# A macaron block on eight cores: nine units of the first FFN in three parts of the contraction, and one GLU unit moved ahead of the convolution

## The chip, the cores and the metric

The kernel runs on the 8 NeuronCores of one Trainium2 chip. Each core takes 1024 of the 8192 positions (2 sequences of 4096) and 32 positions ahead of them as a halo, so T = 1056 columns; no core waits for another. The metric is device time in microseconds of the slowest core. TensorE is called PE, VectorE DVE, ScalarE ACT, GpSimd POOL, SyncE SP.

## What is computed

The reference, cut to what matters here:

```python
ada = (silu(c) @ w_ada + b_ada).reshape(bsz, 3, 3, D)      # shift, scale, gate
n = modulate(rms_norm(h, g_ffn1), ada[:, 0, 0], ada[:, 0, 1])
h = h + 0.5 * ada[:, 0, 2] * swiglu(n, w1_in, w1_out)      # first FFN
n = modulate(rms_norm(h, g_mix), ada[:, 1, 0], ada[:, 1, 1])
proj = n @ w_in
a = a_cols * sigmoid(g_cols)                               # GLU
a = silu(layer_norm(conv31(a) + conv_b)) @ w_a_out + b_a_out
b = (mean_pool(v) - v) @ w_b_group ...                     # windows 2, 4, 8, 16
h = h + ada[:, 1, 2] * ((gate_a * a + gate_b * b) @ w_out)
n = modulate(rms_norm(h, g_ffn2), ada[:, 2, 0], ada[:, 2, 1])
h = h + 0.5 * ada[:, 2, 2] * swiglu(n, w2_in, w2_out)      # second FFN
return rms_norm(h, g_final)
```

with D = 2048, an FFN width of 5632, and swiglu(n) = (silu(n @ w_h) * (n @ w_u)) @ w_out.

## The kernel before, in words

Activations lie transposed: features on the 128 partitions, positions along the columns. hT (fp32, 16 chunks of T columns) holds x and later h, nT (bf16) the normed and modulated input, U is a scratch space, and ring holds ten slots of 128 x 2048 bf16 into which all weights are loaded. Weights are fp32 in memory; each fill is a DMA that POOL issues (line 308) and that casts to bf16, so a slot of 0.52 MB is 1.05 MB read. Slots are handed out in turn, and a fill waits until the slot's last readers are done. A list of operations per engine is written out in program order; each engine runs its list strictly in order, and waits are worked out from the ranges that operations read and write (lines 61 to 106). SP's DMAs are a list of the same kind.

**Start.** SP loads the small parameters, x in four DMAs and then cb, c repeated on all partitions (line 328). ACT squares x, DVE sums, a ones-matmul on PE gives the mean, and rs is its inverse root. Shift and scale of the first FFN come from PE: 32 tiles of w_ada, each 16 matmuls of one column against silu(c) (ada_mm, line 356, into PSUM bank 7), two tiles for each of the 16 chunks, in slots 0 to 7. After each pair DVE adds the biases and rms_apply (line 415) writes chunk kc of nT with one DVE product and one ACT pass.

**Head of the first FFN** (ffn1_head, line 859). Unit 0, that is hidden block 0: its two weight tiles (h and u half) stay in slots 8 and 9, and for each kc the six matmuls (three column blocks of 352, two halves) go in as soon as chunk kc of nT is there. Then ACT makes Silu of cb (line 877), which the scale and gate rows below need.

**Units and output.** The 44 units run in the blocks 0 to 15, 16 to 31 and 32 to 43 (ffn, line 478). A unit is two fills and 96 matmuls of 352 columns, in six groups of 16 (column block, then half), each in a PSUM bank of its own; ACT makes Silu of the h bank, DVE multiplies it by the u bank into the unit's row of Bp in U (ffn_evict, line 458). After each block 16 output chunks add their part to hT (ffn_out_mm, line 467).

**Scale and gate rows.** The other 112 x 128 modulation columns are made on DVE beside the matmuls: a fill of w_adaD and one multiply with a running sum per row (ada_item_dve, line 371). tick() (line 339) emits the next one; two ticks stand ahead of every unit and one ahead of every output chunk. The first 16 give the gate that the first output needs, the first 64 all that the mixer's norm needs.

**Mixer** (line 568). The step list in line 716 gives its order: P is one pooling unit (64 matmuls on PE, sums on DVE), G one GLU unit (as an FFN unit), C one convolution unit: 36 matmuls of 256 columns. GLU units 0 to 2 come ahead of the list. A convolution works on data in four phases; the move into them is 16 small DMAs of SP (to_phase, line 576), units 0 to 2 in one move, and 3 to 7 each after its G. DVE builds the weights of unit c + 1 after unit c (build_w). After the list the layer norm runs on DVE and ACT, under gate matmuls of d = 0 and 1; from_phase (line 583) moves the result back, its last part in eight DMAs of POOL (line 786). For d = 2 and on (line 792) the fills of two gate tiles and one joint tile of w_a_out and w_b are emitted at the top of each d, behind those eight on POOL. SP then reloads h from memory (line 548).

The second FFN and the final norm follow; the change does not touch them.

Of the kernel before, what the change touches and what calls it, by code (L numbers as in the profile page):

```python
# [49 lines left out]
UW = 12544  # L50

# [90 lines left out]
def build_nc():  # L142
# [20 lines left out]
    with es:  # L163
# [30 lines left out]
        for i in range(KC):  # L194
            dma_sems[("sp", i)] = sem("sem_sp%d" % i)
            dma_sems[("rl", i)] = sem("sem_rl%d" % i)
        for i in range(8):
            dma_sems[("xi", i)] = sem("sem_xi%d" % i)
            dma_sems[("zo", i)] = sem("sem_zo%d" % i)
            dma_sems[("zp", i)] = sem("sem_zp%d" % i)  # L200
# [114 lines left out]
        def slot_r(s):  # L315
            return (("ring", s), 0, SLOT_E * 2)
# [11 lines left out]
        S.add("sp", lambda e: e.dma_start(out=tmpflat, in_=cbc), writes=[Btmp.rr(0, 4)], dma="cb")  # L328
# [23 lines left out]
        def ada_fill(kc):  # L352
            s = (2 * kc) % 8
            return (fill_kc(w_ada[2 * kc], s), fill_kc(w_ada[2 * kc + 1], s + 1))

        def ada_mm(kc, slots):
            for i, sl in enumerate(slots):
                col = 16 * i + kc
                sv = slot_view(sl, KC, P)
                for kk in range(KC):  # L360
                    st = ada_first[0]
                    ada_first[0] = False
                    op_mm(psum[ADA_BANK][:, col:col + 1], sv[:, kk, :], scb[:, kk:kk + 1], st, kk == KC - 1,
                          reads=[slot_r(sl), ("scb", 0, 1)], writes=[psr(ADA_BANK)], skip=True)
            for c0 in (kc, 16 + kc):
                op_tt(adaT[:, c0:c0 + 1], psum[ADA_BANK][:, c0:c0 + 1], pp[:, C_BADA + c0:C_BADA + c0 + 1], ALU.add,
                      [psr(ADA_BANK), Bpp.r(0, C_BADA + c0, C_BADA + c0 + 1)], [Bada.r(0, c0, c0 + 1)])
            op_stt(gsT[:, kc:kc + 1], adaT[:, 16 + kc:17 + kc], 1.0, pp[:, C_G1 + kc:C_G1 + kc + 1], ALU.add, ALU.mult,
                   [Bada.r(0, 16 + kc, 17 + kc), Bpp.r(0, C_G1 + kc, C_G1 + kc + 1)], [Bgs.r(0, kc, kc + 1)])
# [108 lines left out]
        def ffn(s, wi, wo, tbs, head, last):  # L478
            for (q0, q1) in ((0, 16), (16, 32), (32, NH)):
# [3 lines left out]
                while q < q1:  # L483
                    sh = fill_kc(wi[q])
                    su = fill_kc(wi[NH + q])
                    tick()
                    tick()
                    ffn_evict(q - q0, pair_mm(sh, su, tbs, False), tbs)
                    q += 1
# [78 lines left out]
        def mixer():  # L568
# [147 lines left out]
            for step in "P0 P1 C0 G3 C1 P2 G4 C2 P3 G5 C3 G6 C4 P4 G7 C5 P5 C6 P6 C7".split():  # L716
# [43 lines left out]

            abs_ = [ab_fill(0), ab_fill(1)]
            sigs = []
# [29 lines left out]
            for d in range(KC):  # L792
                g = d // 4
                if d >= 2:
                    sl_g = [fill_kc(w_in[24 + d]), fill_kc(w_in[40 + d])]
                sl_ab = abs_[d] if d < 2 else ab_fill(d)
# [60 lines left out]
        adas = [ada_fill(kc) for kc in range(2)]  # L857

        def ffn1_head():
            sh = fill_kc(w1_in[0], 8)  # L860
            su = fill_kc(w1_in[NH], 9)

            def ada_step(kc):
                if kc >= 2:
                    adas.append(ada_fill(kc))
                ada_mm(kc, adas[kc])
                rms_apply(0, kc, 0, T)

            ada_step(0)

            def per_kc(kc):
                if kc + 1 < KC:
                    ada_step(kc + 1)

            bks = pair_mm(sh, su, TB3, True, per_kc)
            nbanks[0] = 8
            op_act(sbc, tmpflat, AF.Silu, [Btmp.rr(0, 4)], [SBC_R])
            ffn_evict(0, bks, TB3)
# [12 lines left out]
            return 1  # L891
# [226 lines left out]
```

How the kernel before makes its waits and increments, by code:

```python
        def run_engine(ename, eng):  # L986
            ops = S.ops[ename]
            for i, op in enumerate(ops):
                for (key, val) in op["waits"]:
                    if key[0] == "e":
                        eng.wait_ge(sem_e[key[1]], S.msnum[key[1]][val])
                    else:
                        eng.wait_ge(dma_sems[key[1]], val)
                ins = op["emit"](eng)
                if op["dma"] is not None:
                    ins.then_inc(dma_sems[op["dma"]], 16)
                elif op["ms"]:
                    ins.then_inc(sem_e[ename], 1)
# [18 lines left out]
            @block.sync  # L1017
            def _(e):
                run_engine("sp", e)
                e.wait_ge(sem_o, n_out)
```

## Time and profile before

| | us |
|---|---|
| Median of three runs | 2672.0 (2670.47 to 2673.97) |
| Profiled execution, its own time | 2669.42 |
| Its span on the slowest core (core 3) | 2667.9 |
| Spans of the eight cores | 2661.0 to 2667.9 |
| PE busy | 2525.8 (95%) |
| DVE busy | 938.5 (35%) |
| ACT busy | 403.5 (15%) |

The profile is one execution, taken on the slowest core, and its times count from the first instruction of the span. Busy PE time counts pipelined matmuls and says nothing of their pace. A row of a group gives count, busy time, the mean of one, and the idle time of that engine just before, with what ended it; a row of the timeline gives start and length, and in brackets the idle time before it. A line number may be that of a helper through which many operations go (261 is every matmul), so the names of the tiles tell them apart.

### The profile page before, as it was taken

The page shows a single profiled execution, that of the slowest core. Times are in us where ns is not written, and L with a number is a line of the kernel's source. Part 1 is how long each engine was busy: PE and PEld are TensorE (multiplying, and loading weights), DVE is VectorE, ACT ScalarE, POOL GpSimd, SP SyncE. Part 2 cuts the span into 40 slices and gives each one's busy share as a digit, 9 for nine tenths or more (in the row PEclk, how much of TensorE's full clock was granted, in tenths as well). Part 3 has the DMA queues.
Part 4 walks back from the last instruction along what each step waited for, and adds up shares of the span by engine and source line. Part 5 has one row for each costly group of instructions (what it writes and reads, how often), then busy time and mean ns, then how long its engine had stood idle before and what let it go on. Part 6 is the DMA issues. An engine that isn't in the chain of part 4 may idle for free.

```text
span 2667.9 us, 37479 instructions; the slowest of 8 cores (2661.0 to 2667.9 us)
## 1 busy us (share of the span) xinstructions
PE 2525.8 (95%) x14754; PEld 1411.5 (53%) x14754; DVE 938.5 (35%) x1308; ACT 403.5 (15%) x711; POOL 293.8 (11%) x552
## 2 busy tenths in 40 slices
PE   1489999999999999989999999999999999999997
PEld 1256666666666666567644444444444444444445
DVE  4234445434454415645742223531112101111026
ACT  3210000000000002522511111420000000000013
POOL 1111111111111110000021110000000000000002
PEclk9999999999999999999999999999999999999998
DMA  9999999899998965654195455444444444444435
GB/s 234 171 159 149 147 153 159 131 146 149 149 159 135 147 100 131 132 99 73 22 209 100 74 94 96 70 79 75 74 82 71 79 79 74 77 72 79 68 60 162
DMA packets 99324, 301.37 MB, mean 113 GB/s; under 512 B 11856, under 2 KB 25296, under 8 KB 99024
## 3 DMA queue, kind: packets, MB, share of 16 engines
q0 software_dynamic: 76144, 260.11, 61.5%
q1 hardware_dynamic: 23008, 38.85, 4.5%
q8 instruction: 121, 1.98, 0.3%
q14 instruction: 51, 0.42, 0.1%
HBM read 537.44 MB, written 16.78 MB: 208 GB/s over the span
## 4 chain that ended last, share of the span: by engine, by line
PE 87%; DMA 6%; DVE 2%; ACT 2%; issue 2%; SPq 0%; POOL 0%; DVEq 0%; ACTq 0%; POOLq 0%
PE ps L261 87%; DMA ring<-w_ada 4%; ACT nT L271 1%; DVE U L275 1%; DMA hT<-xT 1%; DMA ring<-w_b 1%; DVE hT L275 0%; SPq L580 0%; DVE hT L286 0%; DVE rs L292 0%; DMA hT<-U 0%; ACT L271 0%; POOL ring L308 0%; ACT rs L271 0%; POOL U L587 0%
## 5 line engine op out<-in xcount | busy, mean ns | idle before, releaser
L261 PE MATMUL ps<-nT,ring 128*128 128x352 bf16 (+2 forms) x9344 | 1663.1, 340 | 16.8 <-ACT nT L271 10.7
L261 PEld LDWEIGHTS ps<-nT,ring 128*128 128x128 bf16 x9344 | 915.9, 98 | 748.2 <-issue 30.3
L261 PE MATMUL ps<-U,ring 128*128 128x352 bf16 (+3 forms) x4480 | 800.5, 339 | 2.7 <-DMA U<-hT 2.7
L261 PEld LDWEIGHTS ps<-U,ring 128*128 128x128 bf16 x4480 | 436.7, 98 | 355.4 <-issue 5.8
L275 DVE TENSOR_TENSOR U<-tmp,ps 128x352 bf16<-128x352 f32 (+1 forms) x220 | 128.8, 587 | 908.2 <-PE ps L261 895.5
L271 ACT ACTIVATE tmp<-ps 128x352 f32<-128x352 f32 (+1 forms) x302 | 158.8, 529 | 1843.5 <-PE ps L261 1829.3
L286 DVE SCALAR_TENSOR_TENSOR hT<-ps,ghT,hT 128x352 f32<-128x352 f32 (+3 forms) x288 | 182.9, 636 | 363.0 <-PE ps L261 362.8
L376 DVE SCALAR_TENSOR_TENSOR ring<-ring,rs 128x2048 bf16<-128x2048 bf16 x112 | 252.9, 2284 | 1.1 <-DMA ring<-w_adaD 1.1
L308 POOL DMA_DIRECT2D ring<-w_in x232 | 123.0, 534 | 985.8 <-PE ps L261 962.4
L308 POOL DMA_DIRECT2D ring<-w_out x118 | 62.4, 529 | 588.0 <-PE ps L261 570.0
L308 POOL DMA_DIRECT2D ring<-w_adaD x112 | 59.3, 529 | 545.5 <-PE ps L261 490.6
L271 ACT ACTIVATE nT<-hT 128x512 bf16<-128x512 f32 (+4 forms) x138 | 79.3, 583 | 198.2 <-DVE hT L286 190.9
L286 DVE SCALAR_TENSOR_TENSOR tmp<-ps,pp_sb,tmp 128x512 f32<-128x512 f32 x58 | 43.5, 751 | 185.8 <-ACT tmp L271 164.8
L275 DVE TENSOR_TENSOR U<-U,nT 128x352 f32<-128x352 f32 (+2 forms) x90 | 63.3, 703 | 71.9 <-ACT nT L271 69.8
L271 ACT ACTIVATE nT<-U,adaT,gsT 128x512 bf16<-128x512 f32 (+3 forms) x80 | 70.5, 906 | 104.9 <-DVE U L275 104.2
L261 PE MATMUL ps<-scb,ring 128*128 128x1 bf16 x512 | 17.9, 165 | 53.5 <-DMA ring<-w_ada 47.7
L275 DVE TENSOR_TENSOR U<-hT,rs 128x512 f32<-128x512 f32 (+3 forms) x80 | 63.8, 809 | 8.4 <-ACT nT L271 7.4
L261 PEld LDWEIGHTS ps<-scb,ring 128*128 128x128 bf16 x512 | 16.3, 104 | 63.6 <-issue 63.6
L261 PE MATMUL ps<-U,ones32D 128*128 128x352 f32 (+1 forms) x16 | 8.4, 652 | 39.7 <-DVE U L275 39.7
L261 PE MATMUL ps<-hT,U 128*128 128x256 bf16 x288 | 35.3, 283 | 7.6 <-DMA hT<-U 7.4
L275 DVE TENSOR_TENSOR U<-id,U 128x1152 bf16<-128x1152 bf16 x32 | 41.3, 1351 | 0.0
L261 PEld LDWEIGHTS ps<-hT,U 128*128 128x128 bf16 x288 | 28.8, 101 | 13.4 <-issue 8.3
(54 smaller groups left out, 397.0 us busy)
## 6 DMA issues: line engine op xcount, KB each, us to landing
ring<-w_in POOLq DMA_DIRECT2D x232, 512.0 KB, 7.3
ring<-w_adaD POOLq DMA_DIRECT2D x112, 512.0 KB, 7.8
ring<-w_out POOLq DMA_DIRECT2D x80, 512.0 KB, 6.4
ring<-w_ada POOLq DMA_DIRECT2D x32, 512.0 KB, 23.9
ring<-w_out POOLq DMA_DIRECT2D x38, 384.0 KB, 6.1
hT<-xT SPq DMA_DIRECT2D x4, 2112.0 KB, 20.3
hscr<-hT SPq DMA_DIRECT2D x16, 512.0 KB, 8.7
hT<-hscr SPq DMA_DIRECT2D x16, 512.0 KB, 15.8
```

Source lines behind the costliest of these rows:

```text
L261: e.matmul(o, l, r, start=st, stop=sp, skip_group_check=sk),
L271: return e.activation(o, i, f, **kw)
L275: S.add(eng, lambda e, o=out_ap, a=in0, b=in1, p=op: e.tensor_tensor(o, a, b, p), reads=reads, writes=writes)
L286: e.scalar_tensor_tensor(o, a, s, b, p0, p1), reads=reads, writes=writes)
L308: S.add("pool", lambda e, o=dst, i=src: e.dma_start(out=o, in_=i, max_dma_last_dim=8192), reads=first_rd, writes=[(("ring", s), eoff * 2, ...
L376: e.scalar_tensor_tensor(o, a, 1.0, b, ALU.mult, ALU.mult, accum_out=acc),
```

## The change

**Head.** Units 0 to 8 (NHEAD = 9) run in the head, each in three parts of the contraction: chunks 0 to 5, 6 to 10 and 11 to 15 (KCUTS). A part's piece is one slot with two DMAs, n chunks of each of the unit's two tiles. HEAD_ORDER is the order of fills and of PE: w_ada tiles (a0 to a31) and parts (u3.1 is part 1 of unit 3). Part 0's sums are copied by ACT as fp32 into a parking place; part 1's are added to it by DVE; in part 2 DVE adds PSUM and parked sum for both halves, ACT makes Silu of the h half and DVE the product, one column block later (run_late). Units 0 to 3 are parked in Bp's own space in U, units 4 to 8 in chunks 0 to 9 of hT, whose x has been used by then; x is loaded again by five SP DMAs of two chunks each, after the last block of units 4 to 8. cb is no longer loaded at the start into tmp, but after the head, behind the reloads in SP's list, into U; ACT's Silu of it stands ahead of unit 9's evictions. The loop goes on at unit 9, w_ada tiles take slots in turn like the rest, and a third tick is put ahead of units 9, 11, 13 and 15 and of every even unit from 32 on, so that 112 come out.

**Mixer.** In the step list each of G3 to G6 comes ahead of one more C than before, and G7 comes behind C4. The fills of d = 2 are emitted right after those of d = 0 and 1, ahead of from_phase.

The diff, cut to its core:

```diff
+NHEAD = 9
+KCUTS = ((0, 6), (6, 11), (11, 16))
+HEAD_ORDER = (
+    "a0 a1 a2 a3 a4 a5 a6 a7 a8 a9 a10 a11 a12 a13 "
+    "u0.0 a14 u1.0 a15 u2.0 a16 u3.0 a17 u4.0 a18 a19 u5.0 a20 u6.0 "
+    "a21 u7.0 a22 u8.0 a23 u0.1 a24 u1.1 a25 u2.1 a26 u3.1 a27 a28 "
+    "u4.1 a29 u5.1 a30 u6.1 a31 u7.1 u8.1 u0.2 u1.2 u2.2 u3.2 u4.2 u5.2 "
+    "u6.2 u7.2 u8.2 "
+).split()
...
-        S.add("sp", lambda e: e.dma_start(out=tmpflat, in_=cbc), writes=[Btmp.rr(0, 4)], dma="cb")
...
                     tick()
                     tick()
+                    if q % 2 == 1 and q0 == 0 or q % 2 == 0 and q0 == 32:
+                        tick()
...
-            for step in "P0 P1 C0 G3 C1 P2 G4 C2 P3 G5 C3 G6 C4 P4 G7 C5 P5 C6 P6 C7".split():
+            for step in "P0 P1 G3 C0 G4 C1 P2 G5 C2 P3 G6 C3 P4 C4 G7 C5 P5 C6 P6 C7".split():
...
             abs_ = [ab_fill(0), ab_fill(1)]
+            g2 = g_fill(2)
+            abs_.append(ab_fill(2))
...
-                    sl_g = [fill_kc(w_in[24 + d]), fill_kc(w_in[40 + d])]
-                sl_ab = abs_[d] if d < 2 else ab_fill(d)
+                    sl_g = g2 if d == 2 else g_fill(d)
+                sl_ab = abs_[d] if d < 3 else ab_fill(d)
...
+        def park(u, hu):
+            if u < 4:
+                return uview(2112 * u + T * hu, 1, T, F32)
+            c = 2 * (u - 4) + hu
+            return Buf(hT[:, c:c + 1, :], "h", c * T * 4, T, 4)
+
+        def head_fill(item):
+            if item[0] == "a":
+                return fill_kc(w_ada[int(item[1:])])
+            u, p = (int(v) for v in item[1:].split("."))
+            k0, k1 = KCUTS[p]
+            n = k1 - k0
+            return fill_slot([(w1_in[u][:, k0:k1, :], n, P, 0), (w1_in[NH + u][:, k0:k1, :], n, P, n * P)])
 
         def ffn1_head():
+            late = []
+
+            def run_late(keep):
+                while len(late) > keep:
+                    late.pop(0)()
+
+            for item in HEAD_ORDER:
+                sl = head_fill(item)
+                if item[0] == "a":
+                    i = int(item[1:])
+                    ada_mm(16 * (i % 2) + i // 2, sl)
+                    if i % 2 == 1:
+                        ada_cols(i // 2)
+                        rms_apply(0, i // 2, 0, T)
+                    continue
+                u, p = (int(v) for v in item[1:].split("."))
+                k0, k1 = KCUTS[p]
+                n = k1 - k0
+                pk = [park(u, hu) for hu in range(2)]
+                for (x, y) in TB3:
+                    w = y - x
+                    ti = tctr[0] % 4
+                    for hu in range(2):
+                        sv = slot_view(sl, n, P, hu * n * P)
+                        bk = new_bank()
+                        for kc in range(k0, k1):
+                            op_mm(psum[bk][:, 0:w], sv[:, kc - k0, :], nT[:, kc, x:y], kc == k0, kc == k1 - 1,
+                                  reads=[slot_r(sl), Bn.r(kc, x, y)], writes=[psr(bk)])
+                        pa, pr = pk[hu].ap3[:, 0, x:y], pk[hu].r(0, x, y)
+                        if p == 0:
+                            op_act(pa, psum[bk][:, 0:w], AF.Copy, [psr(bk)], [pr])
+                        elif p == 1 or hu == 1:
+                            op_tt(pa, psum[bk][:, 0:w], pa, ALU.add, [psr(bk), pr], [pr])
+                        else:
+                            tctr[0] += 1
+                            op_tt(tmp[:, ti, 0:w], psum[bk][:, 0:w], pa, ALU.add, [psr(bk), pr], [Btmp.r(ti, 0, w)])
+                            op_act(tmp[:, ti, 0:w], tmp[:, ti, 0:w], AF.Silu, [Btmp.r(ti, 0, w)], [Btmp.r(ti, 0, w)])
+                    if p == 2:
+                        def fin(u=u, x=x, y=y, w=w, ti=ti, pa=pa, pr=pr):
+                            op_tt(Bp.ap3[:, u, x:y], tmp[:, ti, 0:w], pa, ALU.mult, [Btmp.r(ti, 0, w), pr], [Bp.r(u, x, y)])
+                            if y == T and u >= 4:
+                                i = u - 4
+                                S.add("sp", lambda e: e.dma_start(
+                                    out=hT[:, 2 * i:2 * i + 2, :],
+                                    in_=xT[256 * i:256 * i + 256, :].rearrange("(k p) t -> p k t", p=P)),
+                                    writes=[Bh.rr(2 * i, 2 * i + 2)], dma=("xr", i))
+                        late.append(fin)
+                        run_late(1)
+            run_late(0)
             nbanks[0] = 8
+            cb = Btn.ap3.rearrange("p a b -> p (a b)")[:, 0:D]
+            S.add("sp", lambda e: e.dma_start(out=cb, in_=cbc), writes=[Btn.rr(0, 2)], dma="cb")
+            op_act(sbc, cb, AF.Silu, [Btn.rr(0, 2)], [SBC_R])
             for t in range(112):
                 def item(t=t):
                     ada_item_dve(t)
@@ -888,7 +948,7 @@
                         ada_fin_a(2)
                         ada_fin_b(2)
                 tickq.append(item)
+            return NHEAD
```

## Rows read from the trace of the kernel before

**Rows 1.** The page of the slowest core: its head, parts 1 and 2.

```profile
span 2667.9 us, 37479 instructions; the slowest of 8 cores (2661.0 to 2667.9 us)
...
PE 2525.8 (95%) x14754; PEld 1411.5 (53%) x14754; DVE 938.5 (35%) x1308; ACT 403.5 (15%) x711; POOL 293.8 (11%) x552
...
DMA  9999999899998965654195455444444444444435
```

**Rows 2.** The chain of waits, 0 to 250 us: start us, length us, what.

```profile
67.17 0.58 PE ps L261 x16
...
142.29 0.58 PE ps L261 x16
```

**Rows 3.** The timeline, 0 to 140 us: start us, us, engine line op.

```profile
26.19 4.00 ACT L271 ACTIVATE nT<-hT 128x1056 bf16<-128x1056 f32 x4 [3.11 <-DMA hT<-xT]
...
32.42 4.00 ACT L271 ACTIVATE nT<-hT 128x1056 bf16<-128x1056 f32 x4 [2.23 <-DMA hT<-xT]
...
58.09 0.57 PE L261 MATMUL ps<-scb,ring 128*128 128x1 bf16 x16 [1.91 <-DMA ring<-w_ada]
...
73.82 1.92 PE L261 MATMUL ps<-nT,ring 128*128 128x352 bf16 x6
```

**Rows 4.** The timeline, 138 to 276 us, same columns, idle time and releaser in brackets.

```profile
147.38 1.91 ACT L271 ACTIVATE rs<-tmp 128x2048 bf16<-128x2048 f32 x1
...
152.09 118.20 PE L261 MATMUL ps<-nT,ring 128*128 128x352 bf16 x772 [3.95 <-DVE U L275]
...
155.11 2.28 DVE L376 SCALAR_TENSOR_TENSOR ring<-ring,rs 128x2048 bf16<-128x2048 bf16 x1
...
160.08 0.52 DVE L275 TENSOR_TENSOR U<-tmp,ps 128x352 bf16<-128x352 f32 x1 [2.67 <-PE ps L261]
...
257.85 0.47 ACT L271 ACTIVATE tmp<-ps 128x352 f32<-128x352 f32 x1 [4.31 <-PE ps L261]
...
272.17 0.47 ACT L271 ACTIVATE tmp<-ps 128x352 f32<-128x352 f32 x1 [4.02 <-PE ps L261]
```

**Rows 5.** PE in short stretches: busy us, granted clock, DMA share, GB/s.

```profile
154.00:156.00 2.00, 2.00 (x9) 1.00 1.09 174
...
172.00:174.00 2.00, 2.00 (x15) 1.00 1.05 166
```

**Rows 6.** Groups by line and shape, 150 to 400 us.

```profile
L275 DVE TENSOR_TENSOR U<-tmp,ps 128x352 bf16<-128x352 f32 x48 | 24.8, 519 | 134.2 <-PE ps L261 128.4 <-ACT tmp L271 5.8
...
L286 DVE SCALAR_TENSOR_TENSOR hT<-ps,ghT,hT 128x352 f32<-128x352 f32 x12 | 7.0, 582 | 13.2 <-PE ps L261 13.2
```

**Rows 7.** Groups by line and shape, 0 to 150 us.

```profile
L275 DVE TENSOR_TENSOR U<-hT,rs 128x1056 f32<-128x1056 f32 x16 | 20.1, 1258 | 0.0
```

**Rows 8.** DMA queues: 1341 to 1381 us, then 26 to 40 us: packets, MB, share.

```profile
q0 software_dynamic: 1377, 3.54, 56.6%
q1 hardware_dynamic: 1704, 5.26, 41.0%
...
q1 hardware_dynamic: 520, 2.57, 56.9%
```

**Rows 9.** Busy time by stretch: PE, PEld, DVE, ACT, POOL, clock, DMA share, GB/s.

```profile
975.00:1000.00 25.00, 25.00 (x170) 16.38 (x169) 2.61 (x5) 2.32 (x5) 1.58 (x3) 1.00 0.27 45
```

**Rows 10.** The timeline around the first convolution, and one later.

```profile
1160.47 6.26 PE L261 MATMUL ps<-hT,U 128*128 128x256 bf16 x36 [7.44 <-DMA hT<-U]
...
1297.82 4.55 PE L261 MATMUL ps<-hT,U 128*128 128x256 bf16 x36
```

**Rows 11.** The timeline at the gated merge, 1335 to 1362 us.

```profile
1335.60 4.36 POOL L587 DMA_DIRECT2D U<-hT  x8 [60.69 <-DVE U L275]
...
1355.62 3.61 PE L261 MATMUL ps<-nT,ring 128*128 128x512 bf16 x16 [0.45 <-DMA ring<-w_in]
...
1361.26 0.59 PE L261 MATMUL ps<-hT,ring 128*128 128x512 bf16 x2 [2.02 <-DMA ring<-w_b]
...
1361.68 1.89 PE L261 MATMUL ps<-U,ring 128*128 128x512 bf16 x8
```

More of the change, by code:

```diff
@@ L196, in build_nc @@
             dma_sems[("rl", i)] = sem("sem_rl%d" % i)
+            dma_sems[("xr", i)] = sem("sem_xr%d" % i)
         for i in range(8):
@@ L350, in build_nc, with ada_mm, ada_cols @@
         ada_first = [True]
[L352 to L364, printed above, removed]
+        def ada_mm(col, sl):
+            sv = slot_view(sl, KC, P)
+            for kk in range(KC):
+                st = ada_first[0]
+                ada_first[0] = False
+                op_mm(psum[ADA_BANK][:, col:col + 1], sv[:, kk, :], scb[:, kk:kk + 1], st, kk == KC - 1,
+                      reads=[slot_r(sl), ("scb", 0, 1)], writes=[psr(ADA_BANK)], skip=True)
+        def ada_cols(kc):
             for c0 in (kc, 16 + kc):
@@ L759, in ab_fill, with g_fill @@
                 return fill_slot([(w_a_out[d], 8, P, 0), (w_b[d], 2, P, 1024)])
+            def g_fill(d):
+                return [fill_kc(w_in[24 + d]), fill_kc(w_in[40 + d])]
             abs_ = [ab_fill(0), ab_fill(1)]
+            g2 = g_fill(2)
+            abs_.append(ab_fill(2))
             sigs = []
@@ L856, in build_nc @@
         rms_stats(TB3)
-        adas = [ada_fill(kc) for kc in range(2)]
-        def ffn1_head():
[L860 to L875, printed above, removed]
+        def park(u, hu):
[3 more added lines that the diff above has]
+            return Buf(hT[:, c:c + 1, :], "h", c * T * 4, T, 4)
@@ L876, in ffn1_head @@
             nbanks[0] = 8
-            op_act(sbc, tmpflat, AF.Silu, [Btmp.rr(0, 4)], [SBC_R])
-            ffn_evict(0, bks, TB3)
+            cb = Btn.ap3.rearrange("p a b -> p (a b)")[:, 0:D]
+            S.add("sp", lambda e: e.dma_start(out=cb, in_=cbc), writes=[Btn.rr(0, 2)], dma="cb")
+            op_act(sbc, cb, AF.Silu, [Btn.rr(0, 2)], [SBC_R])
             for t in range(112):
@@ L890, in ffn1_head @@
                 tickq.append(item)
-            return 1
+            return NHEAD
         ffn(0, w1_in, w1_out, TB3, ffn1_head, ffn1_last)
```

## The prediction

> **What bounds the kernel now.** I read the page first. PE is busy for 95% of the span, and over its first four slices, some 270 us, the sixteen DMA engines are at 9 tenths [rows 1]. So almost everything is a matmul stream that cannot shrink here, and what can be won lies where PE stands. The waits of PE by releaser show where that is: between 152 us and 1070 us it waits once, for 4.0 us ahead of unit 1 [rows 4].
>
> The chain of waits over 0 to 250 us is a chain of transfers up to 142 us, and PE alone carries it from 152 us on [rows 2, 4]. The two PE rows in it are the eighth and the last of 32 w_ada tiles, so 24 tiles took 142.29 - 67.17 = 75.1 us, 3.13 us each. A tile is 1.05 MB read as fp32. In that time PE did one unit of 44 (a unit is two weight tiles, 96 matmuls). The timeline then has the first Silu of unit 8 at 257.85 and that of unit 9 at 272.17 [rows 4]: 14.32 us a unit, 0.149 us a matmul, 2.39 us a group of 16. Unit 9 starts one group ahead of its Silu, at 269.8. That is the mark for the head.
>
> DMA is nearly full after the head too, at 8 to 9 tenths in fourteen slices on end [rows 1], until the scale and gate rows run out (0.27 at 975 us) [rows 9].
>
> **The head, part by part.**
>
> *Arrival.* cb (1.05 MB) leaves the start, where SP issues it right behind x; that is one tile's time, 3.13 us. Before, the eighth w_ada tile was the tenth fill (two w1_in tiles lay between) and was used at 67.17. So megabyte k of the new order is usable at 67.17 - 3.13 + 3.13 (k - 10). Fourteen w_ada tiles come first, then part 0 of unit 0: 6 of 16 chunks of two tiles, 0.75 of a tile, so it is there at k = 14.75, 78.9 us. After it come 18 more w_ada tiles and the rest of 18 tiles of weights. The last part-1 piece (44.4 tiles) is usable at 171.7, the last piece of all (50) at 189.
>
> *PE.* From 78.9 on it has 9 x 96 matmuls of 0.149 (128.9 us) and 18 w_ada tiles of 0.57 each [rows 3] (10.3 us). Step by step PE is at or behind the arrivals: unit 1's part is usable at 84.4 and PE free at 84.9; unit 5's at 109.5 against 109.3; unit 8's at 126 against 127; after that PE falls behind by design. Two extras. The first matmuls run at half pace: unit 1 of before took 7.99 us from 152.09 to 160.08 for 32 matmuls that cost 4.8 later [rows 4], 3.2 us more. And tile a28 follows a27 directly, so PE waits until DVE has read the w_ada bank behind the last evictions of u3.1: two adds of 0.58 [rows 6] and the tile's own column sums, less the tile's 0.57, an estimate of 1 us. The head ends at T = 78.9 + 139.2 + 3.2 + 1.0 = 222.3. Against 269.8 this is **47.5 us**.
>
> *Evictions.* Part 0: six ACT copies of 0.47 [rows 4] a unit against 5.4 us of PE. Part 1: six DVE adds from PSUM, each between 0.519 and 0.582 [rows 6], 3.1 to 3.5 us against 4.5. Part 2: six such adds and three products from SBUF (a third of 1.258, so 0.42) [rows 7], 4.4 to 4.8 us against 4.48. That is as long as PE's time, but seven banks hold 5 us of lag, and nine units can build up 3 at most. I cost them at nothing; without that cover it would be 3 us. Each piece issues two DMAs on POOL, about 0.55 us each (4.36 for eight) [rows 11], in 4.5 us of PE: nothing.
>
> *The new wait.* x is reloaded by SP in five transfers of 1.08 MB, each after a third part of units 4 to 8, and cb goes behind all of them. ACT's Silu of cb is queued ahead of every eviction of unit 9, and three scale-and-gate products of 2.28 us [rows 4] stand on DVE ahead of unit 9's products. Alone, 1.08 MB takes 3.1 us (x's quarter of 2.16 MB: 32.42 - 26.19 = 6.23) [rows 3]. SP's transfers come at T-15.4 and every 4.5 us, the last and cb by T+2.5: 18.7 us of work. Five weight fills come from T-17.9 to T: 15.7 us of work. Both together end at T+16.5 at the earliest; with two more fills that unit 9 releases at T+11.9 and T+14.3, at T+22.8. When both queues are backlogged the hardware queue (SP) had 41% of the engines in one stretch and 57% in another [rows 8], so neither goes first: I take cb at T+20. If SP's were served first it would be T+8. With cb's Silu (1.91) ACT and DVE start at T+22. PE can run eight groups into eight banks, and the tenth needs the bank of unit 9's first product: T + 22 + 6.8 + 0.5 = T+29.3, while PE is there at T+21.5. Cost 7.8 us, and after such a stop the pace must recover: 1.7 us after the 7.4 us stop at the convolution [rows 10], 3.2 after the start. I take 2.5: **-10.3 us**, ends 0 and -14.
>
> *After.* Units 9 to 15 need 14 tiles and 18 rows, 100.2 us of DMA for 100.2 of PE; the last twelve 54, 169.0 against 171.8; the other units and both output stages have 11% to spare. All 112 rows still fit. The ten slots hold some two units of lead, so PE should not wait. This is where the lead is thinnest.
>
> **The mixer.** G3 between P1 and C0 covers the wait for the move into phases: 7.44 us, and 36 matmuls that took 6.26 instead of 4.55 behind it [rows 10]: 9.1 us. Later convolutions keep at least a pool step before them, a pattern that shows no PE wait between 1180 and 1300 us. Filling the gates' and branches' tiles of d = 2 ahead of POOL's wait of 60.7 us removes two waits of 0.45 and 2.02 [rows 11]: 2.5 us. DMA is at 1 tenth there [rows 1], and d = 3 takes d = 2's place in the queue, which PE reaches 9 us later. Together **11.6 us**; ends 2.5 (the convolution's wait comes back whole before a later one) and 11.6.
>
> **Sum.** 47.5 - 10.3 + 11.6 = 48.8. The profiled execution took 2669.4 us (span 2667.9 and 1.5 around it), 2.6 below the median of 2672.0. So 2620.6 on its scale, **2623** on the median's.
>
> **Rivals.**
>
> *The reload holds nobody up.* SP's transfers are served first or ACT and DVE catch up within the eight groups. For: cb then lands at T+8 and PE never sees it. Against: the 41% row. Gain 59.1: 2613.
>
> *Pieces in short rows load slower.* Rows of 2.5 to 3 KB in place of 8 KB. x's rows are 4.2 KB and ran at 2.16 MB in 6.23 us, within 5% of the tiles' rate, so little is to be expected. With half as much again per byte the last part-1 piece comes at 191.1, and T is 191.1 + 4.5 + 40.3 = 235.9, 13.6 later: 2637.
>
> *The first FFN becomes transfer-bound.* With both queues busy the engines read 7.08 + 5.26 MB in 40 us [rows 8], 3.4 us a tile. At that price units 9 to 15 lack 8.6 us and the last twelve 11.8; without the ring's lead this gives 20 back: 2643.
>
> *PE stays at half pace in the interleaved stretch: slower than before.* In the old head six matmuls took 1.92 us, 0.32 each, all the way [rows 3], and the granted clock does not show it: it reads 1.00 both where nine matmuls fit into 2 us (by their pace the 1.2 GHz level) and where fifteen do (2.4 GHz) [rows 5]. If w_ada bursts or short waits between the parts hold it down, the 594 matmuls of parts 0 and 1 cost 190.1, the head ends at 78.9 + 190.1 + 10.3 + 40.3 = 319.6, 49.8 past the mark; with the new wait and the mixer's gain 48.5 us slower: 2720. It decides from 285 slow matmuls on (48.8 / 0.171). Against: the old bursts stood between waits as long as themselves, while here PE has work without a break; and behind the two waits at the merge eight matmuls of 512 columns took 1.89 us [rows 11], the upper level.
>
> The Trainium skill (TensorE: Matmul & The Clock Gate, HAM oscillation) says that a kernel whose bursts of matmuls stand between waits for transfers is throttled again ahead of each burst. By that rule this rival comes true if the parts wait for their pieces, and not otherwise; the trace agrees for the old head's bursts, and no row shows the new ones.
>
> **Chances.** Forecast 0.58, no hold-up 0.20, slow pieces 0.09, transfer-bound 0.05, half pace 0.04, unseen 0.04 (half of it no change, half slower). Under 0.2% could not be told from no change. Faster 0.92, same 0.02, slower 0.06. The range 2610 to 2640 takes in the first three cases with their ends (head 43, with DVE's 3 us of lag and as much again in short waits, to 51 without the half-pace start; wait 0 to 14; mixer 2.5 to 11.6).
>
> **What the changed profile should show.** u0.0's first matmul at 79 us, at half pace for about 6 us, then PE without waits; unit 9's first group at 222; a PE wait of some 8 us in unit 10 with an eviction as releaser, ACT standing for cb; PE idle nowhere else before the mixer; 36 matmuls of C0 in 4.55 with no wait; no wait at d = 2. Wrong if PE waits for w_ada or w1_in pieces after 79, if matmuls there take 0.3, or if PE waits for weights between units 9 and 44.

## The result and the profile after

The changed kernel takes 2652.66 us (median of five runs, the lowest 2651.89), the kernel before, beside it on the same chip, 2673.7. The ratio is 0.9929 [0.9911, 0.9946]: faster by 19 us by that ratio and by 21 between the medians, where 49 were forecast. 2652.66 is outside the range of 2610 to 2640. Medians here are over all runs of a kernel, while ratios leave out the runs that fell into a slower state of the chip, so small differences between medians are good to some 2 us.

The profiled execution took 2652.66 us too. Its slowest core is core 2, with 2651.1 against 2667.9 us [rows 1], so 16.8 of the gain are in the two spans. The page after, its head and parts 1 and 2:

```profile
span 2651.1 us, 37822 instructions; the slowest of 8 cores (2642.1 to 2651.1 us)
...
PE 2509.2 (95%) x14634; PEld 1411.0 (53%) x14754; DVE 989.2 (37%) x1416; ACT 427.5 (16%) x765; POOL 313.0 (12%) x588
...
DMA  9999899788998996653284545344444444444435
```

PE still sets the time, at the same 95%. The two traces can be held against each other at marks in PE's list, each trace on its slowest core; a step between two marks is the gain or loss of the stretch between them.

| mark on PE | before | after | ahead | step | forecast |
|---|---|---|---|---|---|
| first group of unit 9 | 269.8 | 239.5 | 30.3 | +30.3 | +47.5 |
| first matmul of the mixer on nT | 1086.95 | 1074.94 | 12.0 | -18.3 | -10.3 |
| first gate matmul | 1302.21 | 1280.74 | 21.5 | +9.5 | +9.1 |
| gates of d = 3 | 1363.41 | 1346.51 | 16.9 | -4.6 | +2.5 |
| end of the span | 2667.9 | 2651.1 | 16.8 | -0.1 | 0 |

The shortfalls are 17.2, 8.0, -0.4, 7.1 and 0.1, together 32.0, and 48.8 - 32.0 = 16.8. So three places hold nearly all of it: the head, the new wait behind it, and the merge at the layer norm.

**The head.** PE's timeline from 60 to 285 us (start, length, in brackets the wait ahead and its releaser) answers to [rows 3, 4]:

```profile
77.19 0.56 PE L272 MATMUL ps<-scb,ring 128*128 128x1 bf16 x16 [2.62 <-DMA ring<-w_ada]
82.09 7.84 PE L272 MATMUL ps<-nT,ring 128*128 128x352 bf16 x36 [4.34 <-DMA ring<-w_in]
...
97.71 5.53 PE L272 MATMUL ps<-nT,ring 128*128 128x352 bf16 x36 [1.63 <-DMA ring<-w_in]
...
106.23 7.21 PE L272 MATMUL ps<-nT,ring 128*128 128x352 bf16 x36 [2.61 <-DMA ring<-w_in]
...
124.76 7.00 PE L272 MATMUL ps<-nT,ring 128*128 128x352 bf16 x36 [3.58 <-DMA ring<-w_in]
...
169.90 0.54 PE L272 MATMUL ps<-scb,ring 128*128 128x1 bf16 x16 [0.64 <-DVE adaT L286]
...
178.73 6.31 PE L272 MATMUL ps<-nT,ring 128*128 128x352 bf16 x30 [2.95 <-DMA ring<-w_in]
...
190.16 68.48 PE L272 MATMUL ps<-nT,ring 128*128 128x352 bf16 x458
270.41 4.57 PE L272 MATMUL ps<-nT,ring 128*128 128x352 bf16 x16 [11.77 <-ACT tmp L282]
277.32 7.96 PE L272 MATMUL ps<-nT,ring 128*128 128x352 bf16 x41 [2.34 <-DVE U L286]
```

(The names of the weights are shared by all fills of one helper; behind 79 us w_in stands for the pieces of w1_in.) The first piece is 0.75 of a tile and came 4.9 us behind the last w_ada tile, 82.09 - 77.19; at 3.13 us a tile it would have been 2.35. PE waited for pieces eight times, 16.2 us in all with that first one. Behind the four longer waits (2.61 to 4.34 us) the pace falls: 36 matmuls in 7.84, 7.21 and 7.00 us and 30 in 6.31, against 5.53 and 4.63 behind no wait or a short one, 7.1 us in all where 3.2 were forecast. The first 330 of the 458 matmuls of the long stretch end the head: 190.16 + 330 x 68.48 / 458 = 239.5.

The DMA view of 79 to 172 us says how fast the pieces came. It counts the bytes written, bf16, half of those read; a stretch of whole tiles in the kernel before ran at 170 GB/s.

```profile
DMA packets 6499, 14.02 MB, mean 151 GB/s; under 512 B 720, under 2 KB 4368, under 8 KB 6490
```

**The new wait.** SP, ACT and DVE behind the head:

```profile
228.81 12.78 SPq L928 DMA_DIRECT2D hT<-xT  x4
241.69 0.84 SPq L937 DMA_DIRECT2D U<-cbc  x1
...
268.00 1.91 ACT L282 ACTIVATE rs<-U 128x2048 bf16<-128x2048 f32 x1 [27.86 <-DMA U<-cbc]
...
270.02 2.29 DVE L382 SCALAR_TENSOR_TENSOR ring<-ring,rs 128x2048 bf16<-128x2048 bf16 x1 [28.97 <-ACT rs L282]
```

and the queues (packets, MB written, share of the engines) from 224.4, where the reloads begin, to 267.9 us; hardware is SP's queue, software POOL's:

```profile
q0 software_dynamic: 1006, 3.66, 50.7%
q1 hardware_dynamic: 1504, 6.46, 47.1%
```

cb landed at 267.9; with T for the end of the head, 239.5, as in the prediction, that is T + 28.4. Neither queue went ahead of the other. PE stood for 11.8 + 2.3 us, and the 57 matmuls behind the two waits took 12.5 us instead of 8.5.

**The mixer.** The first convolution and the merge, PE and POOL, answer to [rows 10, 11]:

```profile
1155.25 4.11 PE L272 MATMUL ps<-hT,U 128*128 128x256 bf16 x36
...
1314.31 4.36 POOL L595 DMA_DIRECT2D U<-hT  x8 [36.41 <-DVE U L286]
...
1318.66 1.12 POOL L319 DMA_DIRECT2D ring<-w_in  x2
...
1327.62 1.86 PE L272 MATMUL ps<-U,ring 128*128 128x512 bf16 x4 [9.36 <-DMA U<-hT]
```

The convolution has neither its wait of 7.44 us nor the slow 36 matmuls. The two waits at d = 2 are gone too. But PE's wait for the eight moves out of the phases, one row above those in the profile of before and not reckoned with, is 9.4 us where it was 2.7 (5.7 to 9.4 over the eight cores, before 2.4 to 3.1). That row in the kernel before:

```profile
1342.68 1.86 PE L261 MATMUL ps<-U,ring 128*128 128x512 bf16 x4 [2.65 <-DMA U<-hT]
```

### The profile page after: what moved, and what is told of

Its sections match the earlier page's. It is cut to its first block, busy times and chain, and to the rows that moved or that the text cites. A ratio compares the mean times of both kernels' runs of the same rounds, so it can differ in the third digit from the quotient of the medians.

```text
span 2651.1 us, 37822 instructions; the slowest of 8 cores (2642.1 to 2651.1 us)
## 1 busy us (share of the span) xinstructions
PE 2509.2 (95%) x14634; PEld 1411.0 (53%) x14754; DVE 989.2 (37%) x1416; ACT 427.5 (16%) x765; POOL 313.0 (12%) x588
## 4 chain that ended last, share of the span: by engine, by line
PE 87%; DMA 6%; DVE 2%; ACT 2%; issue 2%; SPq 1%; DVEq 0%; POOL 0%; ACTq 0%; POOLq 0%
PE ps L272 87%; DMA ring<-w_in 3%; ACT nT L282 1%; DMA hT<-xT 1%; DVE U L286 1%; DMA U<-cbc 1%; DVE rs L303 1%; SPq L595 1%; DVE hT L297 0%; DMA U<-hT 0%; ACT L282 0%; DVE hT L286 0%; ACT rs L282 0%; ACT hT L282 0%; DVE rs L286 0%
## 5 line engine op out<-in xcount | busy, mean ns | idle before, releaser
L272 PE MATMUL ps<-nT,ring 128*128 128x352 bf16 (+2 forms) x9266 | 1652.4, 339 | 43.1 <-DMA ring<-w_in 16.2
L272 PEld LDWEIGHTS ps<-U,ring 128*128 128x128 bf16 x4480 | 436.9, 98 | 362.8 <-issue 13.6
L282 ACT ACTIVATE tmp<-ps 128x512 f32<-128x512 f32 (+1 forms) x275 | 146.0, 534 | 1728.4 <-PE ps L272 1709.5
L286 DVE TENSOR_TENSOR U<-tmp,ps 128x352 bf16<-128x352 f32 (+1 forms) x193 | 114.6, 596 | 785.5 <-PE ps L272 778.4
L319 POOL DMA_DIRECT2D ring<-w_in x268 | 142.2, 534 | 1169.5 <-PE ps L272 1142.0
L297 DVE SCALAR_TENSOR_TENSOR tmp<-ps,pp_sb,tmp 128x512 f32<-128x512 f32 x58 | 43.5, 751 | 187.4 <-ACT tmp L282 169.5
L303 DVE RECIPROCAL rs<-rs 128x352 f32<-128x352 f32 (+4 forms) x12 | 29.0, 2438 | 14.9 <-ACT rs L282 14.9
L282 ACT ACTIVATE U<-ps 128x256 f32<-128x256 f32 (+2 forms) x62 | 26.2, 434 | 47.1 <-PE ps L272 46.9
## 6 DMA issues: line engine op xcount, KB each, us to landing
ring<-w_ada POOLq DMA_DIRECT2D x32, 512.0 KB, 22.8
```

Of the source, the lines that this page charges most:

```text
L272: e.matmul(o, l, r, start=st, stop=sp, skip_group_check=sk),
L282: return e.activation(o, i, f, **kw)
L286: S.add(eng, lambda e, o=out_ap, a=in0, b=in1, p=op: e.tensor_tensor(o, a, b, p), reads=reads, writes=writes)
L297: e.scalar_tensor_tensor(o, a, s, b, p0, p1), reads=reads, writes=writes)
L303: S.add("dve", lambda e, o=out_ap, i=in_ap: e.reciprocal(o, i), reads=reads, writes=writes)
L319: S.add("pool", lambda e, o=dst, i=src: e.dma_start(out=o, in_=i, max_dma_last_dim=8192), reads=first_rd, writes=[(("ring", s), eoff * 2, ...
```

## The experiments

The theory after this reading: (1) the pieces load slowly, (2) cb comes late because it stands behind the reloads, and (3) at the merge POOL's weight fills now go out with no gap behind the eight moves and delay them. Rivals: for (1), that PE or DVE and not the pieces sets the head; for (3), that it is the fills of d = 2, emitted ahead. The runs were made on several chips: each ratio is against the kernel before on the same chip (medians of 2673.5 to 2677.7), while "below the changed kernel" is against 2652.66.

### The pieces in one row, one DMA

```diff
-            return fill_slot([(w1_in[u][:, k0:k1, :], n, P, 0), (w1_in[NH + u][:, k0:k1, :], n, P, n * P)])
+            return fill_slot([(w1_hd[p][u], 2 * n, P, 0)])
```

w1_hd holds the same weights, laid out so that both halves of a piece lie behind each other: rows of 6 or 5 KB and nothing between them.

> Edit: the weights of units 0 to 8 are laid out in memory piece by piece, so that a piece is one DMA of 128 rows of 6 KB (part 0) or 5 KB (parts 1 and 2) in place of two DMAs with rows of 3 and 2.5 KB; bytes and order as in the changed kernel. Theory (a piece costs more per byte because its rows are short and its DMAs two): PE's waits on w_in and w_ada in the head fall from 36 us to below 28, the head ends some 10 us earlier, about 2642. Rival (a piece is slow for another reason, such as the engines' uneven progress with a deep queue, or its first touch of memory): waits and time within 3 us of the changed kernel.

Measured: 2634.9 us, 0.9864 [0.984, 0.9888], 17.8 below the changed kernel. PE's timeline:

```profile
77.17 0.56 PE L274 MATMUL ps<-scb,ring 128*128 128x1 bf16 x16 [2.50 <-DMA ring<-w_ada]
79.65 6.98 PE L274 MATMUL ps<-nT,ring 128*128 128x352 bf16 x36 [1.92 <-DMA ring<-w_hd]
...
170.72 68.48 PE L274 MATMUL ps<-nT,ring 128*128 128x352 bf16 x458
250.58 3.86 PE L274 MATMUL ps<-nT,ring 128*128 128x352 bf16 x16 [11.38 <-ACT tmp L284]
```

The first piece takes 2.48 us, the long stretch begins at 170.72, and the head ends at 170.72 + 49.3 = 220.1; forecast were 222.3. So the forecast's sum of PE's work holds within 2.2 us, and the load of the pieces is the whole shortfall of the head. The DMA view of 79 to 172 us:

```profile
DMA packets 5124, 15.72 MB, mean 169 GB/s; under 512 B 571, under 2 KB 571, under 8 KB 5113
```

### Short rows by themselves: w_ada tiles in three DMAs, in the kernel before

```diff
-            return (fill_kc(w_ada[2 * kc], s), fill_kc(w_ada[2 * kc + 1], s + 1))
+            return tuple(fill_slot([(w_ada[2 * kc + i][:, 0:6, :], 6, P, 0), (w_ada[2 * kc + i][:, 6:11, :], 5, P, 768),
+                                    (w_ada[2 * kc + i][:, 11:16, :], 5, P, 1408)], s + i) for i in range(2))
```

> Edit: in the kernel before, each w_ada tile is loaded by three DMAs with rows of 3, 2.5 and 2.5 KB (chunks 0 to 5, 6 to 10, 11 to 15) into its slot in place of one with rows of 8 KB; nothing else. It measures what a cut costs by itself, since the old head is a chain of these tiles at 3.13 us. Theory (short rows load slower): 4.0 to 6 us a tile, 28 us or more for the 32 tiles, time 2700 us or more. Rival (cut rows load as fast; the pieces of the changed kernel are slow because they come from two tiles or at a deep queue): 3.1 to 3.3 us a tile, time within 5 us of 2673.5.

Measured: 2691.36 us, 1.0071 [1.0052, 1.0091]. The eighth and the last w_ada tile on PE:

```profile
72.61 0.56 PE L261 MATMUL ps<-scb,ring 128*128 128x1 bf16 x16 [2.55 <-DMA ring<-w_ada]
...
155.25 0.57 PE L261 MATMUL ps<-scb,ring 128*128 128x1 bf16 x16 [3.53 <-DMA ring<-w_ada]
```

24 tiles in 82.6 us are 3.44 a tile against 3.13 [rows 2], 10% more: neither the theory's 4 to 6 us nor the rival's 3.1 to 3.3. Rows as short as a piece's, 8 KB apart, cost little here, where all three parts of a tile are read one after the other. Unit 1 starts at 164.88 instead of 152.09, 12.8 of the 20.7 us between the two profiled spans; the rest is at the merge, where PE waits 7.3 to 12.7 us for the moves (what sets that is told below). Short rows alone are not the cause of the slow pieces, and three runs looked for what else is particular to a piece.

### The same rows from dense blocks, and from rows of 6 or 5 KB

First, each half of a piece as a dense block of its own, in two DMAs:

```diff
+            return fill_slot([(w1_hd[p][u, 0], n, P, 0), (w1_hd[p][u, 1], n, P, n * P)])
```

> The changed kernel, with each half of a piece read by a DMA of its own as before (rows of 3 or 2.5 KB), but from a dense block of its own in DRAM, so that its rows follow each other without gaps. Theory A, rows taken out of tiles of 8 KB pitch are what is slow: pieces arrive as in the run with one DMA a piece (first matmul of unit 0 near 79.7 us, PE's waits on the weights of the stream 2 to 4 us, nine units through at about 220), and the time is some 2635. Theory B, it is the short rows or the second DMA of each piece, wherever they come from: pieces arrive as in the changed kernel (first matmul at 82, waits on these weights some 15 us, nine units through at 239), 2652.

Then the 6 or 5 KB rows of the first run, in two DMAs that each take half of every row, so that there are gaps again:

```diff
+            return fill_slot([(w1_hd[p][u][:, 0:n, :], n, P, 0), (w1_hd[p][u][:, n:2 * n, :], n, P, n * P)])
```

> The layout of the run with one DMA a piece (6 or 5 KB rows, one behind the other), but read in two DMAs, each taking half of every row. Theory B, short rows or the second DMA: as the changed kernel, 2652. Theory A, gaps between the rows that a DMA reads: the gaps are there again, though smaller (a pitch of 6 or 5 KB in place of 8), so between: nine units through at 225 to 239 and 2640 to 2652; if it is as fast as one DMA a piece (2635) while the dense blocks are slow, neither theory holds.

Measured, beside a kernel before of 2677.65 us on that chip: 2645.98 us, 0.99 [0.9858, 0.9942], and 2643.95 us, 0.987 [0.9852, 0.9887]. The times are too loose to part them, also because PE's wait for the moves at the merge, which these runs leave alone, lies between 5.6 and 15.0 us in them. The traces of the head are clear. The DMA view of 79 to 172 us, dense blocks:

```profile
DMA packets 7167, 15.22 MB, mean 164 GB/s; under 512 B 796, under 2 KB 4883, under 8 KB 7157
```

and half rows:

```profile
DMA packets 7170, 15.21 MB, mean 164 GB/s; under 512 B 794, under 2 KB 4891, under 8 KB 7160
```

The last w_ada tile ahead of the pieces and the long stretch on PE, dense blocks, then half rows:

```profile
78.74 0.56 PE L274 MATMUL ps<-scb,ring 128*128 128x1 bf16 x16 [2.36 <-DMA ring<-w_ada]
...
178.45 68.48 PE L274 MATMUL ps<-nT,ring 128*128 128x352 bf16 x458
```

```profile
78.60 0.56 PE L274 MATMUL ps<-scb,ring 128*128 128x1 bf16 x16 [2.35 <-DMA ring<-w_ada]
...
178.03 68.48 PE L274 MATMUL ps<-nT,ring 128*128 128x352 bf16 x458
```

That w_ada tile came 1.3 to 1.6 us later on this chip than in the changed kernel, before any piece was read, so the distance between the two rows is what counts. In the mean of the eight cores it is 99.1 and 97.9 us, against 111.4 in the changed kernel and 94.3 with one DMA. So theory A has most of it, and theory B a rest of 4 to 5 us. But gaps of 2.5 to 3 KB did no harm beyond that rest, which the gap theory did not foresee. What was left apart from gaps is the pitch: rows that begin 8 KB apart.

### The same short rows at a pitch of 8.5 KB

```diff
+    w1_hd = nc.dram_tensor("w1_hd", [2 * NHEAD, P, KC + 1, P], F32, kind="ExternalInput").ap()
...
+            return fill_slot([(w1_hd[u][:, k0:k1, :], n, P, 0), (w1_hd[NHEAD + u][:, k0:k1, :], n, P, n * P)])
```

Each row of the 18 tiles is padded by 512 bytes that nobody reads; the two DMAs, their rows and their gaps stay.

> The changed kernel, its pieces read as they are there (two DMAs a piece, rows of 3 or 2.5 KB out of whole tiles), but from copies of the 18 tiles whose rows lie 8.5 KB apart in place of 8 (each row is padded by one chunk that nobody reads). The gaps stay as long as they are, only the pitch is no power of two any more. Theory C, it is the pitch of exactly 8 KB (every row of a part begins at the same place modulo 8 KB): the pieces come as from the dense blocks, DMA near 164 GB/s from 79 to 172 us, the long stream after the nine units begins near 177 us, and the time is some 2641 against a before of 2673. Rival A2, it is the gaps of 5 to 5.5 KB between the rows whatever their pitch: 151 GB/s, the stream begins near 188.5, 2652.

Measured: 2638.52 us, 0.9865 [0.9836, 0.9893], against a before of 2674.05. The DMA view of 79 to 172 us:

```profile
DMA packets 7297, 15.22 MB, mean 164 GB/s; under 512 B 811, under 2 KB 5064, under 8 KB 7287
```

and PE's timeline at the first piece:

```profile
76.45 0.57 PE L273 MATMUL ps<-scb,ring 128*128 128x1 bf16 x16 [2.03 <-DMA ring<-w_ada]
79.66 7.06 PE L273 MATMUL ps<-nT,ring 128*128 128x352 bf16 x36 [2.64 <-DMA ring<-w_hd]
...
176.62 68.48 PE L273 MATMUL ps<-nT,ring 128*128 128x352 bf16 x458
```

The first piece takes 3.2 us instead of 4.9, and from the last w_ada tile to the long stretch it is 99.1 us in the mean of the cores, as with the dense blocks. Theory C's forecast is met: of the 17.1 us between the changed kernel (111.4) and the run with one DMA a piece (94.3), 12.3 go with the padded copy, and 4.8 with two DMAs of short rows instead of one. That it is the pitch of 8 KB as such is not shown. The copy also lies elsewhere: the two tiles of a piece are 44 tiles apart in w1_in and nine in the copy, and no run read a copy with its pitch left at 8 KB. Against the pitch alone speak the cut w_ada tiles, which kept it and lost 10%. Why the pieces of w1_in are slow stays open to that extent. The Trainium skill (DMA: Bandwidth & Descriptors, Latency and other measured facts) tells of HBM rows whose pitch is a large power of two, names channel aliasing as an inference, and advises padding or dense tiles. Its figures, for copies between HBM tensors, begin at a pitch of 512 KiB, where 207 GB/s of 214 are left, so by them, as an estimate, 8 KB would cost next to nothing. Here the stretch with pieces read out of w1_in ran 8% slower (151 against 164 GB/s, w_ada's whole tiles included), and the copy with 512 bytes of padding a row gave that back.

### cb ahead of the reloads

```diff
-            cb = Btn.ap3.rearrange("p a b -> p (a b)")[:, 0:D]
-            S.add("sp", lambda e: e.dma_start(out=cb, in_=cbc), writes=[Btn.rr(0, 2)], dma="cb")
-            op_act(sbc, cb, AF.Silu, [Btn.rr(0, 2)], [SBC_R])
...
+                    if i == 31:
+                        S.add("sp", lambda e: e.dma_start(out=cb, in_=cbc), writes=[Btn.rr(0, 2)], dma="cb")
...
+                if item == "u4.2":
+                    op_act(sbc, cb, AF.Silu, [Btn.rr(0, 2)], [SBC_R])
```

> Edit: cb is put on SP's list right after the last w_ada tile, ahead of the five reloads of x, and ACT's Silu of it ahead of unit 4's third part. Theory (cb lands late because it stands behind the reloads in SP's list, and ACT's Silu of it holds every eviction of unit 9): PE's waits of 11.8 us on ACT and 2.3 on DVE in unit 10 go, and the half-paced matmuls behind them, some 16 us in all: about 2637 us against 2652.7. Rival (the evictions of the third parts themselves, DVE busy to 93% there, hold unit 9 up): a wait of over 8 us stays and the time stays within 4 us of 2652.7.

Measured: 2636.65 us, 0.9869 [0.985, 0.9889], 16.0 below the changed kernel. PE's timeline has no wait from the third parts on, in this view to 300 us and beyond it to the mixer's norm:

```profile
192.27 108.04 PE L272 MATMUL ps<-nT,ring 128*128 128x352 bf16 x712 [3.28 <-DMA ring<-w_in]
```

The theory holds to within a microsecond: the reloads themselves hold up nobody; the wait was cb's place in SP's list.

### The merge

Four runs. The step list alone, put into the kernel before (its diff is the line of the change):

> Edit: the kernel before with the new step list alone. Theory (one GLU unit covers the move into phases): the wait at the first convolution (4.9 to 8.4 us over the cores) and the slow matmuls behind it go, 9 us faster, about 2664.5; the wait on the moves out stays at 2.4 to 3.1, since POOL still pauses for 1.25 us ahead of the fills of d = 2. Rival (the new step list lengthens the moves out or lacks a convolution's input later): that wait grows to 6 us or more, or PE waits at a later convolution; time 2667 or more.

Measured: 2662.28 us, 0.9963 [0.9947, 0.998], some 10 us by that ratio. The convolution's wait is gone here too. PE waits 2.6 to 3.2 us for the moves on seven cores, and 8.6 us on core 2, although POOL pauses for 1.25 us there as on the others; why is open.

The fills of d = 2 alone, put into the kernel before:

> Edit: the kernel before with the tiles of d = 2 filled ahead and nothing else. Theory (what counts for the moves out is that POOL pauses between its eight moves and the next fills, and that pause hangs on where the instruction stands in POOL's list): four fills more ahead of the moves shift it, the wait on the moves grows to 6 us or more, and the time rises by 1 to 4 us in spite of the two waits saved. Rival (the pause stays): waits on the moves of 2.4 to 3.1, no wait on d = 2's tiles, time 1 to 2.5 us lower.

Measured: 0.9997 [0.9985, 1.0009], no change, where the theory had 1 to 4 us more. The waits for w_in and w_b are gone, and the one for the moves is 7.0 instead of 2.7 us on the slowest core, 3.7 to 7.0 over the eight:

```profile
1347.43 1.86 PE L261 MATMUL ps<-U,ring 128*128 128x512 bf16 x4 [6.98 <-DMA U<-hT]
```

POOL's timeline says why, first the kernel before, where POOL pauses for 1.25 us between the eight moves and the fills:

```profile
1341.22 1.12 POOL L308 DMA_DIRECT2D ring<-w_in  x2 [1.25 <-issue]
```

then with the fills of d = 2 ahead:

```profile
1336.03 2.21 POOL L587 DMA_DIRECT2D U<-hT  x4 [36.03 <-DVE U L275]
1339.76 2.17 POOL L587 DMA_DIRECT2D U<-hT  x4 [1.52 <-issue]
1341.92 1.12 POOL L308 DMA_DIRECT2D ring<-w_in  x2
```

The pause has moved four instructions up, just the four DMAs that now come ahead. It stands at a place in POOL's list, not at these operations. Ahead of the fills it gave the moves a start; among the moves it delays four of them.

The changed kernel with the fills of d = 2 put back:

```diff
-            g2 = g_fill(2)
-            abs_.append(ab_fill(2))
...
-                    sl_g = g2 if d == 2 else g_fill(d)
-                sl_ab = abs_[d] if d < 3 else ab_fill(d)
+                    sl_g = g_fill(d)
+                sl_ab = abs_[d] if d < 2 else ab_fill(d)
```

> Edit: the tiles of d = 2 are again filled at the top of d = 2, behind POOL's eight moves; all else as in the changed kernel. Theory (with d = 2 loaded ahead, POOL issues the next fills with nothing between, and the last small moves out of the phases land behind them): the wait on these moves falls from 5.7 to 9.4 us (over the cores) to about 3, waits of 1 to 2.5 us on d = 2's tiles come back, net 4 us faster, about 2649. Rival (the new step order brings the longer wait): it stays at 6 to 9 us, and the time rises by 1 to 3 us.

A miss: 2653.01 us, 0.9928 [0.9908, 0.9947], nothing gained. PE waits 7.7 to 11.7 us for the moves on the eight cores, and the pause does not come back:

```profile
1327.36 1.86 PE L272 MATMUL ps<-U,ring 128*128 128x512 bf16 x4 [9.74 <-DMA U<-hT]
...
1313.32 4.37 POOL L595 DMA_DIRECT2D U<-hT  x8 [60.75 <-DVE U L286]
1317.68 1.12 POOL L319 DMA_DIRECT2D ring<-w_in  x2
```

So it is not the fills of d = 2 as such; what this run and the changed kernel share is the lost gap, whichever fills come next. That was tried directly: in the changed kernel the first fill of d = 3 waits until the moves have landed.

```diff
-                first_rd = [Bh.r(11)] if not slot_used else []
+                first_rd = [Bh.r(11)] if not slot_used else list(after)
...
-                return [fill_kc(w_in[24 + d]), fill_kc(w_in[40 + d])]
+                return [fill_kc(w_in[24 + d], after=[Bz.rr(0, 8)] if d == 3 else ()), fill_kc(w_in[40 + d])]
```

> Edit: the first fill of d = 3 waits until all moves out of the phases have landed; d = 2 stays loaded ahead. Theory (fills slow the last moves): the wait on the moves falls to 3 us or less, and nothing waits at d = 2; d = 3's tiles start 2 to 3 us after the old start and are needed 9 us after d = 2 begins, so at most 2 us are given back: about 2647. Rival (it is SP's reload of h, not the fills, that the moves wait behind): the wait stays over 5 us, and a wait at d = 3 comes on top, 2653 or more.

Measured: 2644.18 us, 0.9898 [0.9881, 0.9915], 8.5 below the changed kernel. PE waits 2.6 to 3.0 us for the moves on all eight cores, and POOL's fills come 2.73 us later:

```profile
1321.70 1.02 PE L272 MATMUL ps<-U,ring 128*128 128x512 bf16 x4 [2.67 <-DMA U<-hT]
...
1315.07 4.37 POOL L595 DMA_DIRECT2D U<-hT  x8 [36.37 <-DVE U L286]
1322.16 0.56 POOL L319 DMA_DIRECT2D ring<-w_in  x1 [2.73 <-DMA U<-hT]
```

SP's reload of h was left as it was, so the rival falls: it is the fills that delay the moves.

### All three mended

One DMA a piece, cb ahead of the reloads, and the fill that waits for the moves, in one kernel:

> Edit: the changed kernel with cb ahead of the reloads, pieces laid out in memory row by row, and the fill of d = 3 behind the moves. Theory (three separate losses): their gains of 16.0, 17.8 and 8.5 us add up, about 2610 us; PE's waits between 80 us and the mixer are under 10 us in all, apart from those on the norm. Rival (they share a cause: with the head faster, the reloads and cb collide with the weights and PE waits for those): 2620 us or more, with PE waits on w_in or w_ada past 170 us.

Measured over five rounds: 2610.19 us, 0.9768 [0.9751, 0.9785]. It beats both kernels, by 63.7 us the one before and by 42.5 the changed one. The three gains apart are 17.8 + 16.0 + 8.5 = 42.3: within the spread they add, as for three separate causes. From 80 us to the norm PE waits 4.0 us in all. Its timeline from the third parts on:

```profile
173.67 126.50 PE L274 MATMUL ps<-nT,ring 128*128 128x352 bf16 x847 [0.33 <-DVE hT L288]
```

## Why the prediction was wrong

**Arrival: the step that failed first, 17.2 us.** The prediction charged a piece by its bytes, at 3.13 us for 1.05 MB, and put all of its trust in x's rows, which ran within 5% of that. x's rows have a pitch of their own length; a piece takes 3 or 2.5 of every 8 KB. The first piece came at 82.1 in place of 78.9, PE waited for others up to 178.7, and the four longer waits each brought a slow restart, 7.1 us of them in place of 3.2. The rival "pieces in short rows load slower" is what happened, with a chance of 0.09. Its head was 13.6 us late, the measured one 17.2. Its reason was only a part: 4.8 of 17.1 us come from the two DMAs of short rows, and 12.3 from how these rows lie in w1_in, which the padded copy gave back.

**PE: right within 2.2 us, in part by errors that cancel.** With the pieces in time the head ends at 220.1 (forecast 222.3). In that run the slow start cost 1.5 us in place of 3.2, and a w_ada tile between two parts 0.41 in place of the 0.57 of its row, whose end overlaps the next matmuls: over 18 tiles that is some 3 us. Against this stand a start 0.75 us later and 2.4 us of waits for weights in place of the 1 us of a28. The wait of a28 for DVE is 0.64 us in the changed kernel. The evictions cost nothing.

**The new wait: the right mechanism, mis-sized by 8.0 us.** The releaser, the place (unit 10) and the slow restart are as forecast. cb was taken at T + 20, between T + 16.5 and T + 22.8, and came at T + 28.4. The transfers were those that the upper end counted. From 224.4 us, T - 15.1, to 267.9 SP's queue moved 6.46 MB, that is all six of its transfers, and POOL's wrote 3.66 MB, that is seven fills of twice as many bytes read. But the sum let the work begin at T - 17.9, and charged some 3.1 us for 1.05 MB read, where 13.8 MB read in 43.5 us are 3.3: 2.8 us each. The prediction had a price for both queues at work, 3.4 us a tile, in its rival on the transfer-bound FFN [rows 8], and did not use it here. The last 2.8 us are the choice of a middle between its two ends, while neither queue was done before the other. The hardware queue's share, 47.1% against 50.7%, lay between the 41% and the 57% of [rows 8].

**Units 9 to 44 and the first FFN's transfers: right.** Behind 290 us PE waits for nothing before the mixer.

**The convolution: right**, 9.5 against 9.1.

**d = 2: the step as put was right, and worth nothing.** Both waits are gone. The prediction asked who waits for these fills, but not what shares the engines with the eight moves, and took PE's wait for the moves as unchanged. Weight fills now follow the moves with no gap, and they do so with d = 2's fills put back too, so PE's wait for the moves grows by 6.7 us. The step of -4.6 in place of +2.5 is this, and the run that lets the moves land first gives 8.5 back.

**Half pace:** the sentence on the Trainium skill's rule (TensorE: Matmul & The Clock Gate, HAM oscillation) set the condition that parts wait for their pieces, and they did. By rows, the loss was 7.1 us, in four parts only: in the others 36 matmuls took 5.53 us, not the 11.5 of that rival. The rule has the direction right, and the price is that of a restart behind each of the four longer waits.

By its own list of what would prove it wrong, the first entry, waits for pieces behind 79 us, came true. The sign of the whole held, and that of each term but d = 2.

## What to carry to other kernels

A load's price is its bytes only where the rows in memory lie as those that gave the price did: cutting a part out of a tile changes row length, pitch and number of DMAs. Lay the parts out as one DMA each, or at least densely or padded, before the cut is judged; one DMA each gave back 17.8 us here. In a list of transfers that are issued in order, put what an engine waits for ahead of bulk that nobody needs yet: cb ahead of five reloads was worth 16 us. And ask of small, urgent moves what large fills will be in flight beside them, since an accidental gap may be all that protects them.

## What the runs showed that was not expected

- A piece read out of w1_in, in rows 8 KB apart, can take twice its time: in the mean of the eight cores the first one was used 5.0 us behind the last w_ada tile, against 2.3 with one DMA. Dense blocks gave 2.8, half rows 2.6, the padded copy 3.4, so for this piece padding gave back only a part.
- Eight small moves (4.4 us to issue) keep PE waiting for 2.4 to 3.2 us when the fills follow 1.25 us or more behind them (before, the step list alone, the two kernels with the gated fill; one core of 32 has 8.6), and for 5.6 to 15.0 when they follow at once (all others that keep the eight together; with the pause among the eight it was 3.7 to 7.0).
- POOL's pause of 1.25 us ahead of the fills has no cause that the trace shows. Four DMAs more ahead of it moved it four up (1.52 us there); in the changed kernel, and with w_ada in three DMAs, it is not there at all. Why is open.
- The granted clock shows some of the slow restarts and not others: 124 to 128 us reads 0.57 with 12 matmuls, 82 to 86 reads 1.00 with 14.

```profile
82.00:86.00 4.00, 3.91 (x14) 2.11 (x15) 0.00 (x0) 0.60 (x2) 0.00 (x0) 1.00 0.99 128
...
124.00:128.00 4.00, 3.24 (x12) 1.71 (x13) 0.00 (x0) 0.86 (x2) 0.00 (x0) 0.57 1.03 171
```
